# Which buffer slot the prefix's token tiles take, and at which steps two weight units are loaded

## The chip, the cores and the metric

The kernel runs on all 8 cores of one Trainium2 chip. Each core computes its own 256 of the 2048 output rows and sends nothing to the others. The metric is the device time of the slowest core in microseconds (us): 442.13 for the kernel before, the median of three runs that lie between 441.75 and 442.31. Spans and clocks of single cores come from one execution taken by the hardware profiler.

The engines are TensorE (PE, its weight loads PEld), VectorE (DVE), ScalarE (ACT), GpSimd (POOL), and SyncE (SP), on which this kernel issues every DMA. Each runs its own list of instructions in order and waits on semaphores; SP's list is called the queue here, because a DMA whose semaphore has not come holds back every DMA written behind it.

## The reference

One layer of a hybrid encoder: a combined input projection, then two head groups side by side (sliding-window attention with sinks, and gated linear attention with a recurrence over 64-row chunks), an output projection, and a SwiGLU feed-forward network. The change touches the part that feeds the linear attention's state:

```python
def gla_chunk_recurrence(q, k, v, log_a):
    ...
    G = jnp.cumsum(log_a.astype(f32).reshape(B, nc, CHUNK, GLA_HEADS, GLA_DK), axis=2)
    G_tot = G[:, :, -1]
    k_dec = kc * jnp.exp(G_tot[:, :, None] - G)
    dS = jnp.einsum('bnthk,bnthv->nbhkv', k_dec, vc)
    a_chunk = jnp.exp(G_tot).transpose(1, 0, 2, 3)

    def step(S, inp):
        a_c, dS_c = inp
        S = a_c[..., None] * S + dS_c
        return S, S
    ...
u = rms_norm(h, mix_norm_g[l])
proj = u @ w_in[l]
```

A core needs the state S as it stands before its first row, so it sums the decayed outer products of all rows ahead of its own, the prefix.

## The kernel before

A core's rows come in tiles of 128: two own tiles (0 and 1), an edge tile (2, the rows just ahead and the meta tokens), and 15 prefix tiles (3 to 17, the last of them tile 2's rows again in another role). `NR` is 18, `TILES` 2, `PRE` 15 and `TWO` 5. Every prefix tile is loaded twice from memory, once with features on the partitions (`raw_f`, for the products with the key and gate weights) and once with tokens on the partitions (`raw_t`, for the mean square of each row and for the outer products). Matrices are split into a high part and a rest (`_hi`, `_lo`), and each product is made of three matmuls.

The prefix stage is a loop over steps j = 0 to 14, written once for each engine. In step j ACT evacuates the keys of tile j+3, makes gates and decays of the two tiles before it, squares token tile j+4 with a row sum (L528), makes the high part of feature tile j+5 (L519) and of token tile j+3 (`prep_tok`, L548). DVE makes the gate logarithms and decayed keys, turns the row sum into a reciprocal root (L894, L874 to L878), and makes the rests: feature tile j+5 (`prep_lo`, L888), then token tile j+3 (`tok_lo`, L902). In steps 8, 10 and 12 it also makes the rest of one weight unit (`split`, L863 or L861), written last in the step. PE makes the key product of a tile, one turn (L1409), the gate product (L1415), and from step 3 on the outer products of the token tile j (12 matmuls, L1454 to L1456). The very first of them also waits for the attention's mean on DVE (L1005), which stands in DVE's list of step 2 behind the root.

The transfers of the stage are written out in SP's list (L392 to L398): for each tile pi from 5 to 17 the feature tile pi+1 (L343), the token tile pi (L354), and in some steps a weight unit (L335). All are 512 KB.

- A feature load waits until the rest of the tile two before it is made.
- A token load waits for the tile that had its slot before: its squares (`x_sq`), and if it is a prefix tile, its rest (`t_lo_ok`). Tiles 0 to 4 alternate between slots 0 and 1; from tile 5 on there are three slots, handed out by `tok_slot` (L319).
- A weight unit has one of four slots and waits for the rest of the unit four before it (`w_lo_ok`). Six units are loaded in the stage: the units OUT 0, OUT 1 and V2 0 to V2 3, numbers 21 to 26. Number 25 waits for DVE's split of step 8, number 26 for that of step 10. ACT and DVE first touch the units 25 and 26 after the stage's last step.

After the stage come the state, the output projection and the feed-forward network, whose weight units SP streams in the same four slots.

Of the kernel before, what the change touches and what calls it, by code (L numbers as in the profile page):

```python
# [72 lines left out]

FILL = 2
SPLIT_STEPS = (8, 10, 12)


A1_UNITS = KT // 2 + 1
# [33 lines left out]
INDEX = {name: n for n, (name, _, _) in enumerate(UNITS)}  # L112
# [11 lines left out]
def program(nc, sem, dram):  # L124
# [192 lines left out]
    TWO = TILES + 3  # L317

    def tok_slot(pi):  # L319
        return pi % 2 if pi < TWO else (pi - TWO + 2) % 3  # L320

    def tok_value(pi):
        return 16 * sum(tok_slot(i) == tok_slot(pi) for i in range(pi + 1))
# [6 lines left out]
    def sync(sp):  # L330
        def load_unit(n):
            slot, width = n % RAW_SLOTS, UNITS[n][1]
            if n >= RAW_SLOTS:
                sp.wait_ge(w_lo_ok, n - RAW_SLOTS + 1)
            sp.dma_start(raw[slot][:, 0:width], source(n)).then_inc(raw_in[slot], 16)  # L335
# [5 lines left out]
        def load_feat(pi):  # L341
            sp.wait_ge(x_lo_ok, x_count(pi - 2))
            sp.dma_start(raw_f[pi % 2][:, :], x_source(pi, "feat")).then_inc(f_in[pi % 2], 16)  # L343

        def load_tok(pi):
            b = tok_slot(pi)
            before = [i for i in range(pi) if tok_slot(i) == b]
            if before:
                sp.wait_ge(x_sq, before[-1] + 1)
                if before[-1] > TILES:  # L350
                    sp.wait_ge(t_lo_ok, before[-1] - TILES)
            elif b == 2:
                sp.wait_ge(pv_mm, 2 * TILES)
            sp.dma_start(raw_t[b][:, :], x_source(pi, "tok")).then_inc(t_in[b], 16)  # L354
# [28 lines left out]
        for n in range(INDEX["V", 1], INDEX["R", 3] + 1):  # L383
            load_unit(n)
            if n in (INDEX["KZ", 1], INDEX["R", 0]):
                pi = TILES + 1 + (n == INDEX["R", 0])
# [3 lines left out]
        n = INDEX["OUT", 0]  # L390
        load_feat(TWO)
        for pi in range(TWO, NR):  # L392
            if pi + 1 < NR:
                load_feat(pi + 1)
            load_tok(pi)
            if n < INDEX["OUT", 2] and pi % 2:
                load_unit(n)
                n += 1  # L398
        for n in range(INDEX["OUT", 2], INDEX["OUT", 5]):
# [84 lines left out]
    def scalar(act):  # L484
# [3 lines left out]
        def split(count=1, until=None):  # L488

            for n in range(split_next[0], INDEX[until] + 1 if until else split_next[0] + count):  # L490
                name, width, pieces = UNITS[n]
                hi, _ = unit_target(n)
                act.wait_ge(raw_in[n % RAW_SLOTS], 16 * (n // RAW_SLOTS + 1))
                if name[0] != "KZ" and RING_INDEX[name] >= RING:
                    act.wait_ge(w_used, RING_INDEX[name] - RING + 1)
                for o, w, k in pieces:
                    g = unit_gain(n, k)
                    if g is None:
                        e = act.activation(hi[:, o:o + w], raw[n % RAW_SLOTS][:, o:o + w], ACT.Copy)  # L499
                    else:  # L500
                        e = act.activation(hi[:, o:o + w], raw[n % RAW_SLOTS][:, o:o + w], ACT.Copy, scale=g)  # L501
                e.then_inc(w_hi_ok, 1)
                split_next[0] = n + 1
# [203 lines left out]
        for j in range(PRE):  # L707
# [25 lines left out]
            if j in extra:  # L733
                extra[j]()
            if j in SPLIT_STEPS:
                split()
# [111 lines left out]
    def vector(dve):  # L848
        split_next = [0]

        def split(count=1, until=None):

            for n in range(split_next[0], INDEX[until] + 1 if until else split_next[0] + count):
                name, width, pieces = UNITS[n]
                hi, lo = unit_target(n)
                dve.wait_ge(w_hi_ok, n + 1)
                for o, w, k in pieces:
                    c = slice(o, o + w)
                    g = unit_gain(n, k)
                    if g is None:  # L860
                        e = dve.tensor_tensor(lo[:, c], raw[n % RAW_SLOTS][:, c], hi[:, c].bitcast(F32), ALU.subtract)  # L861
                    else:
                        e = dve.scalar_tensor_tensor(out=lo[:, c], in0=raw[n % RAW_SLOTS][:, c], scalar=g,  # L863
                                                     in1=hi[:, c].bitcast(F32), op0=ALU.mult, op1=ALU.subtract)
                e.then_inc(w_lo_ok, 1)
                split_next[0] = n + 1
# [33 lines left out]
        def tok_lo(j):  # L900
            dve.wait_ge(t_hi_ok, j + 1)
            dve.tensor_tensor(t_lo[j % 3][:, :], raw_t[tok_slot(j + TILES + 1)][:, :], t_hi[j % 3][:, :].bitcast(F32),  # L902
                              ALU.subtract).then_inc(t_lo_ok, 1)
# [212 lines left out]
        for j in range(PRE):  # L1116
# [20 lines left out]
            tok_lo(j)  # L1137
            if j in SPLIT_STEPS:
                split()
# [604 lines left out]
    with everything, nc.Block() as block:  # L1744
        @block.sync
        def _(sp):
            sync(sp)

        @block.gpsimd
        def _(pool):  # L1750
            gpsimd(pool)

        @block.scalar
        def _(act):
            scalar(act)

        @block.vector
        def _(dve):
            vector(dve)

        @block.tensor
        def _(pe):
            tensor(pe)
# [110 lines left out]
```

## Time and profile before

| | before |
|---|---|
| median of three runs | 442.13 us (441.75 to 442.31) |
| the profiled execution's own time | 441.4 us |
| its span (slowest core, core 3) | 439.6 us |
| spans of the eight cores | 431.4 to 439.6 us |
| busy share PE / DVE / ACT on core 3 | 91% / 66% / 60% |
| chain that ended last, by engine | PE 61%, DVE 18%, DMA 11%, ACT 4%, issue 3% |
| of it, DMA of prefix token tiles | 3% |

Busy time of an engine is the time in which it has an instruction in execution, and does not tell whether anyone waits for it. The chain that ended last is followed back from the last instruction, at each step to what released it. The metric's time is 1.8 us above the span in the profiled execution (441.4 against 439.6), and the median of the runs is 0.7 us above that execution's time.

### The profile page before, as it was taken

How to read it: one execution, taken by the hardware profiler on the slowest of the kernel's cores; microseconds unless marked ns; L12 is line 12 of the kernel's file. 1: busy time of each engine (PE TensorE's matmuls, PEld its weight loads, DVE VectorE, ACT ScalarE, POOL GpSimd, SP SyncE). 2: the span in 40 equal slices, each digit the busy share in tenths (PEclk: the TensorE clock that was granted, in tenths of full speed). 3: DMA queues.
4: the chain of work that ended last, by engine and by line, in shares of the span. 5: the costliest groups of instructions: out<-in, count | busy, mean ns of one | idle time of the engine just before them, and what ended most of it. 6: DMA issues, size and time to landing. Idle time of an engine off the chain costs nothing.

```text
span 439.6 us, 6102 instructions; the slowest of 8 cores (431.4 to 439.6 us)
## 1 busy us (share of the span) xinstructions
PE 402.1 (91%) x2131; PEld 333.1 (76%) x2131; DVE 288.7 (66%) x609; ACT 264.9 (60%) x524; POOL 7.2 (2%) x16
## 2 busy tenths in 40 slices
PE   3887989995799998999979999999999999999993
PEld 2665777784698887977948888888888889888882
DVE  2546956666799998987776668556565566554324
ACT  4476557886689868955646685645463644643213
POOL 0003200000000000000000000000000000000000
PEclk9998999999699999999999999999999999999999
DMA  6977673034665544313823477646556474576002
GB/s 205 271 215 240 197 215 121 1 143 145 192 204 184 190 182 146 113 41 118 272 90 103 136 242 216 209 147 195 188 152 231 143 262 174 177 257 211 23 0 95
DMA packets 22030, 73.04 MB, mean 166 GB/s; under 512 B 3216, under 2 KB 3440, under 8 KB 22000
## 3 DMA queue, kind: packets, MB, share of 16 engines
q1 hardware_dynamic: 22000, 72.66, 50.7%
q8 instruction: 17, 0.28, 0.3%
q14 instruction: 13, 0.11, 0.1%
HBM read 71.60 MB, written 1.05 MB: 165 GB/s over the span
## 4 chain that ended last, share of the span: by engine, by line
PE 61%; DVE 18%; DMA 11%; ACT 4%; issue 3%; SPq 2%; DVEq 0%; ACTq 0%
PE bank L1662 9%; PE bank L1661 9%; PE bank L1660 9%; PE bank L1717 5%; PE bank L1719 5%; PE bank L1718 5%; DVE wl L863 3%; DMA raw<-w_in 3%; DMA raw_t<-pre_tok 3%; DVE x_lo L902 2%; DMA raw_t<-own_tok 2%; DVE p_lo L888 2%; DMA prev_mask<-first_mask 2%; PE bank L1454 2%; PE bank L1557 1%
## 5 line engine op out<-in xcount | busy, mean ns | idle before, releaser
L863 DVE SCALAR_TENSOR_TENSOR wl<-raw,gains,wh 128x512 fp32r<-128x512 f32 (+2 forms) x144 | 99.8, 751 | 38.2 <-ACT wh L501 38.2
L501 ACT ACTIVATE wh<-raw,gains 128x512 fp32r<-128x512 f32 (+2 forms) x144 | 92.8, 714 | 24.7 <-DMA raw<-w_in 13.6
L1662 PE MATMUL bank<-wl,ht_hi 128*128 128x512 f32 (+1 forms) x192 | 72.8, 379 | 0.0
L1660 PE MATMUL bank<-wh,ht_hi 128*128 128x512 f32 (+1 forms) x192 | 72.3, 376 | 0.0
L1661 PE MATMUL bank<-wh,ht_lo 128*128 128x512 f32 (+1 forms) x192 | 72.0, 375 | 0.0
L1326 PE MATMUL bank<-wh,x_hi 128*128 128x512 f32 (+1 forms) x72 | 30.5, 423 | 13.0 <-DVE wl L863 13.0
L1661 PEld LDWEIGHTS bank<-wh,ht_lo 128*128 128x128 f32 x192 | 36.1, 188 | 7.6
L1660 PEld LDWEIGHTS bank<-wh,ht_hi 128*128 128x128 f32 x192 | 36.1, 188 | 7.0
L1662 PEld LDWEIGHTS bank<-wl,ht_hi 128*128 128x128 f32 x192 | 36.0, 188 | 6.9
L861 DVE TENSOR_TENSOR wl<-raw,wh 128x1024 fp32r<-128x1024 f32 x22 | 26.6, 1223 | 21.7 <-ACT wh L499 21.4
L499 ACT ACTIVATE wh<-raw 128x1024 fp32r<-128x1024 f32 x22 | 22.7, 1056 | 22.6 <-PE bank L1719 17.0
L1297 PE MATMUL bank<-kz_hi,p_hi 128*128 128x272 f32 x120 | 36.0, 300 | 0.1
L1717 PE MATMUL bank<-wh,a_hi 128*128 128x512 f32 x88 | 35.2, 400 | 0.0
L1299 PE MATMUL bank<-kz_hi,p_lo 128*128 128x272 f32 x120 | 34.7, 289 | 0.0
L1719 PE MATMUL bank<-wl,a_hi 128*128 128x512 f32 x88 | 34.7, 394 | 0.0
L1298 PE MATMUL bank<-kz_lo,p_hi 128*128 128x272 f32 x120 | 34.6, 288 | 0.0
L1718 PE MATMUL bank<-wh,a_lo 128*128 128x512 f32 x88 | 34.5, 392 | 0.0
L1454 PE MATMUL bank<-x_hi,kd_hi 128*128 128x512 f32 (+1 forms) x60 | 24.7, 411 | 5.7 <-DVE stat L1005 5.5
L1328 PE MATMUL bank<-wh,x_lo 128*128 128x512 f32 (+1 forms) x72 | 28.8, 400 | 0.0
L1329 PE MATMUL bank<-wl,x_hi 128*128 128x512 f32 (+1 forms) x72 | 28.8, 400 | 0.0
L1326 PEld LDWEIGHTS bank<-wh,x_hi 128*128 128x128 f32 x72 | 14.4, 200 | 18.6 <-DVE wl L863 14.0
L1455 PE MATMUL bank<-x_lo,kd_hi 128*128 128x512 f32 (+1 forms) x60 | 24.3, 404 | 0.0
(220 smaller groups left out, 751.3 us busy)
## 6 DMA issues: line engine op xcount, KB each, us to landing
raw<-w_gu SPq DMA_DIRECT2D x44, 512.0 KB, 4.3
raw<-w_down SPq DMA_DIRECT2D x22, 512.0 KB, 4.8
raw<-w_in SPq DMA_DIRECT2D x19, 512.0 KB, 7.8
raw_f<-pre_feat SPq DMA_DIRECT2D x16, 512.0 KB, 5.1
raw_t<-pre_tok SPq DMA_DIRECT2D x16, 512.0 KB, 5.1
raw<-w_out SPq DMA_DIRECT2D x8, 512.0 KB, 5.3
raw<-w_kz SPq DMA_DIRECT2D x4, 272.0 KB, 3.3
raw_f<-own_feat SPq DMA_DIRECT2D x4, 256.0 KB, 5.9
```

The lines of the kernel that those rows point to most:

```text
L501: e = act.activation(hi[:, o:o + w], raw[n % RAW_SLOTS][:, o:o + w], ACT.Copy, scale=g)
L863: e = dve.scalar_tensor_tensor(out=lo[:, c], in0=raw[n % RAW_SLOTS][:, c], scalar=g, in1=hi[:, c].bitcast(F32), op0=ALU.mult, op1=ALU.subt ...
L1297: pe.matmul(out, hi, w_hi, start=start, stop=False)
L1298: pe.matmul(out, hi, w_lo, start=False, stop=False)
L1299: return pe.matmul(out, lo, w_hi, start=False, stop=stop)
L1326: pe.matmul(bank[:, 0:width], hi, w_hi, start=k == 0, stop=False)
L1660: pe.matmul(bank[:, 0:w], hi, w_hi, start=k == 0, stop=False)
L1661: pe.matmul(bank[:, 0:w], lo, w_hi, start=False, stop=False)
L1662: e = pe.matmul(bank[:, 0:w], hi, w_lo, start=False, stop=k == KT - 1)
L1717: pe.matmul(out, hi, w_hi, start=k == 0, stop=False)
L1718: pe.matmul(out, lo, w_hi, start=False, stop=False)
L1719: return pe.matmul(out, hi, w_lo, start=False, stop=k == HT - 1)
```

## The change

Two edits, both in SP's list and in the function that names a slot.

`tok_slot` counts the three slots the other way round from tile 5 on. Tile 5 keeps slot 2. Tile 6 takes slot 1 where it took 0, tile 7 slot 0 where it took 1, and so on. From tile 8 on the tile that had the slot before is still the one three back. Only for tiles 6 and 7 does it differ: tile 6 follows tile 3 (it followed 4), and tile 7 follows tile 4 (it followed 3).

The weight units of the stage are loaded at the steps pi = 5, 7, 9, 11, 14, 16 and no longer at 5, 7, 9, 11, 13, 15.

```diff
+UNIT_STEPS = (5, 7, 9, 11, 14, 16)
...
     def tok_slot(pi):
-        return pi % 2 if pi < TWO else (pi - TWO + 2) % 3
+        return pi % 2 if pi < TWO else (TWO + 2 - pi) % 3
...
             load_tok(pi)
-            if n < INDEX["OUT", 2] and pi % 2:
+            if pi in UNIT_STEPS:
                 load_unit(n)
                 n += 1
```

The first place is SP's list around the token tiles 6 and 7, before. `raw_f` and `raw_t` with their slot numbers are feature and token tiles, `raw` a weight unit. The token tiles here are tile 6 (in `raw_t0`) and tile 7 (in `raw_t1`).

```order
L354 DMA raw_t2<-pre_tok 128x1024 [waits pv_mm]
L335 DMA raw1<-w_out 128x1024 [waits w_lo_ok]
L343 DMA raw_f1<-pre_feat 128x1024 [waits x_lo_ok]
L354 DMA raw_t0<-pre_tok 128x1024 [waits t_lo_ok,x_sq]
L343 DMA raw_f0<-pre_feat 128x1024 [waits x_lo_ok]
L354 DMA raw_t1<-pre_tok 128x1024 [waits t_lo_ok,x_sq]
L335 DMA raw2<-w_out 128x1024 [waits w_lo_ok]
```

The same place in the changed kernel, whose lines have numbers higher by two:

```order
L356 DMA raw_t2<-pre_tok 128x1024 [waits pv_mm]
L337 DMA raw1<-w_out 128x1024 [waits w_lo_ok]
L345 DMA raw_f1<-pre_feat 128x1024 [waits x_lo_ok]
L356 DMA raw_t1<-pre_tok 128x1024 [waits t_lo_ok,x_sq]
L345 DMA raw_f0<-pre_feat 128x1024 [waits x_lo_ok]
L356 DMA raw_t0<-pre_tok 128x1024 [waits t_lo_ok,x_sq]
L337 DMA raw2<-w_out 128x1024 [waits w_lo_ok]
```

No row has moved; tile 6's slot, and with it the count of `t_lo_ok` that its load waits for, is another: 1 in place of 2, and for tile 7's load 2 in place of 1.

The second place is SP's list from token tile 13 to tile 17, before. Tile 13 is in the first `raw_t1`, tile 14 in the first `raw_t2`, and `raw1<-w_in` and `raw2<-w_in` are the weight units 25 and 26.

```order
L354 DMA raw_t1<-pre_tok 128x1024 [waits t_lo_ok,x_sq]
L335 DMA raw1<-w_in 128x1024 [waits w_lo_ok]
L343 DMA raw_f1<-pre_feat 128x1024 [waits x_lo_ok]
L354 DMA raw_t2<-pre_tok 128x1024 [waits t_lo_ok,x_sq]
L343 DMA raw_f0<-pre_feat 128x1024 [waits x_lo_ok]
L354 DMA raw_t0<-pre_tok 128x1024 [waits t_lo_ok,x_sq]
L335 DMA raw2<-w_in 128x1024 [waits w_lo_ok]
L343 DMA raw_f1<-pre_feat 128x1024 [waits x_lo_ok]
L354 DMA raw_t1<-pre_tok 128x1024 [waits t_lo_ok,x_sq]
L354 DMA raw_t2<-pre_tok 128x1024 [waits t_lo_ok,x_sq]
```

And in the changed kernel, where tile 13 is in the first `raw_t0`:

```order
L356 DMA raw_t0<-pre_tok 128x1024 [waits t_lo_ok,x_sq]
L345 DMA raw_f1<-pre_feat 128x1024 [waits x_lo_ok]
L356 DMA raw_t2<-pre_tok 128x1024 [waits t_lo_ok,x_sq]
L337 DMA raw1<-w_in 128x1024 [waits w_lo_ok]
L345 DMA raw_f0<-pre_feat 128x1024 [waits x_lo_ok]
L356 DMA raw_t1<-pre_tok 128x1024 [waits t_lo_ok,x_sq]
L345 DMA raw_f1<-pre_feat 128x1024 [waits x_lo_ok]
L356 DMA raw_t0<-pre_tok 128x1024 [waits t_lo_ok,x_sq]
L337 DMA raw2<-w_in 128x1024 [waits w_lo_ok]
L356 DMA raw_t2<-pre_tok 128x1024 [waits t_lo_ok,x_sq]
```

Each of the two units has moved behind one more pair of a feature and a token tile. On PE, DVE and ACT no instruction moves; those that touch a token tile name another of the three buffers.

## Rows read from the trace of the kernel before

**Rows 1.** Core 3: busy us PE, PEld, DVE, ACT, POOL (instructions); PEclk, DMA share, GB/s.

```profile
240.00:430.00 190.00, 190.00 (x891) 155.93 (x890) 107.76 (x160) 95.83 (x153) 0.00 (x0) 1.00 0.53 174
```

**Rows 2.** Spans and mean granted TensorE clock of four of the cores.

```profile
core 0: 437.8 us, clock 0.983
...
core 2: 436.4 us, clock 0.976
core 3: 439.6 us, clock 0.986
core 4: 438.2 us, clock 0.976
```

**Rows 3.** Chain of waits, core 3: start us, length us, what.

```profile
102.92 1.14 DVE x_lo L902
104.14 5.15 DMA raw_t<-pre_tok
...
155.70 1.21 DVE wl L863
156.92 0.33 SPq L335
...
158.08 6.80 DMA raw_t<-pre_tok
...
212.72 5.21 DMA raw<-w_out
```

**Rows 4.** Timeline of SP, core 3: start us, us, engine, line, operation, out<-in.

```profile
96.33 0.33 SPq L343 DMA_DIRECT2D raw_f<-pre_feat  x1
...
104.52 0.43 SPq L343 DMA_DIRECT2D raw_f<-pre_feat  x1
105.04 0.37 SPq L354 DMA_DIRECT2D raw_t<-pre_tok  x1
```

**Rows 5.** Timeline of ACT, core 3; in brackets the idle time before, and its releaser.

```profile
105.09 1.05 ACT L548 ACTIVATE x_hi<-raw_t 128x1024 fp32r<-128x1024 f32 x1
109.31 1.06 ACT L528 ACTIVATE squares<-raw_t 128x1024 bf16<-128x1024 f32 x1 [3.17 <-DMA raw_t<-pre_tok]
...
114.23 1.05 ACT L528 ACTIVATE squares<-raw_t 128x1024 bf16<-128x1024 f32 x1
```

**Rows 6.** Timeline of DVE, core 3.

```profile
96.23 1.22 DVE L902 TENSOR_TENSOR x_lo<-raw_t,x_hi 128x1024 fp32r<-128x1024 f32 x1
...
110.50 0.15 DVE L894 TENSOR_SCALAR stat<-stat 128x1 f32<-128x1 f32 x1 [3.24 <-ACT squares L528]
...
119.12 0.29 DVE L921 CAST z_t<-bank 96x128 fp32r<-96x128 f32 x1 [1.67 <-PE bank L1409]
...
122.31 0.43 DVE L929 SCALAR_TENSOR_TENSOR u<-bank,u 128x256 f32<-128x256 f32 x1 [0.34 <-ACT u L568]
...
166.09 0.15 DVE L894 TENSOR_SCALAR stat<-stat 128x1 f32<-128x1 f32 x1 [1.27 <-ACT squares L528]
```

**Rows 7.** Timeline of PE, core 3: the first outer product.

```profile
112.53 0.76 PE L1454 MATMUL bank<-x_hi,kd_hi 128*128 128x512 f32 x1 [5.54 <-DVE stat L1005]
```

**Rows 8.** Core 3, busy time and clock, columns as in rows 1.

```profile
112.00:114.00 2.00, 1.47 (x4) 1.21 (x5) 1.75 (x6) 1.54 (x5) 0.00 (x0) 0.50 0.94 377
```

**Rows 9.** Timeline of DVE, core 5: the wait for PE at this place.

```profile
109.89 0.29 DVE L921 CAST z_t<-bank 96x128 fp32r<-96x128 f32 x1 [1.31 <-PE bank L1409]
```

**Rows 10.** Core 5, busy time and clock, columns as in rows 1.

```profile
105.00:107.00 2.00, 2.00 (x7) 1.52 (x6) 1.67 (x6) 1.52 (x5) 0.00 (x0) 0.50 0.84 242
```

**Rows 11.** Timeline of DVE, core 4: the same two waits.

```profile
110.09 0.15 DVE L894 TENSOR_SCALAR stat<-stat 128x1 f32<-128x1 f32 x1 [2.10 <-ACT squares L528]
...
118.81 0.29 DVE L921 CAST z_t<-bank 96x128 fp32r<-96x128 f32 x1 [1.77 <-PE bank L1409]
```

**Rows 12.** Timeline of DVE, core 0: the first of the two waits.

```profile
109.32 0.15 DVE L894 TENSOR_SCALAR stat<-stat 128x1 f32<-128x1 f32 x1 [2.65 <-ACT squares L528]
```

**Rows 13.** Tile raw_t, core 3: its 18 loads.

```profile
DMA to landing us min/median/max: 3.3/5.3/9.9
```

## The prediction

> **What bounds the kernel now.** I read four views in this order. First the busy time by stretches: from 240 us to 430 us PE is busy for all 190.00 us [rows 1], so nothing that SP does there can move the end. The prefix stage ahead of it is where time can be had. Second the spans of the cores, since the metric is the slowest core: core 3 ends last at 439.6 us, core 4 follows 1.4 us behind, then core 0 and core 2 [rows 2]. Third the chain that ended last: in the prefix stage it twice leaves the engines and runs through a token tile's transfer, once for 5.15 us and once for 6.80 us [rows 3]. Both times the step before the transfer is a DVE instruction and an issue on SP. Fourth the timelines of ACT, DVE and PE around these two transfers, which tell how much of each is really waited for.
>
> The first transfer is that of token tile 6. SP issues it at 104.14 us, just after DVE has made the rest of token tile 4 in step 1 (102.92 + 1.14 = 104.06 us) [rows 3]. ACT is done with its own work at 105.09 + 1.05 = 106.14 us and then waits 3.17 us for the tile [rows 5]. DVE waits 3.24 us for ACT [rows 6], and PE, whose first outer product waits for DVE's attention mean behind that, 5.54 us [rows 7].
>
> The second is that of token tile 14. DVE ends the rest of a token tile at 155.70 us, makes the weight unit's rest until 156.91 us, and only then can SP issue unit 25 (156.92 us), then the feature tile, then token tile 14 at 158.08 us [rows 3]. DVE waits 1.27 us for the squares of that tile [rows 6].
>
> **The change, part by part.** *Slots.* With tile 6 in slot 1 its load waits for tile 3, not tile 4. The rest of token tile 3 is done at 96.23 + 1.22 = 97.45 us [rows 6]. The feature load ahead of it in SP's list was issued at 96.33 us [rows 4], so it holds nothing back. Tile 6 is thus issued at about 97.5 us, 6.6 us sooner. Its first reader is free at 106.14 us, which leaves 8.6 us; the median landing of these tiles is 5.3 us and the longest 9.9 us [rows 13]. At the median all of ACT's 3.17 us goes; at the longest 1.3 us of it stays. I take all of it: **3.17 us**. The rest of DVE's 3.24 us, 0.07 us, stays, since DVE has to wait for the end of the squares in any case.
>
> Tile 7's load now waits for tile 4, which is what tile 6's did, so it goes out at 104.14 us, 0.9 us before its old 105.04 us [rows 4]. The feature load between them goes out earlier too, since the rest that it waits for was made before and only tile 6 stood ahead of it (it went at 104.52 us [rows 4], right behind tile 6). So two transfers that were issued within the same us ahead of tile 7 are out of its way. ACT squares tile 7 at 114.23 us now and at 114.23 - 3.17 = 111.06 us then [rows 5], 6.9 us after the issue: more than the median, less than the longest. I cost this at nothing and keep the other case as a rival.
>
> *The clock behind the first wait.* From 112 us to 114 us PE runs at a granted clock of 0.50, the 1.2 GHz level, after the 5.54 us without work [rows 7, 8]. The 12 outer products take that long that DVE waits another 1.67 us for PE's turn behind them [rows 6]. With the stall gone PE's gap is 5.54 - 3.17 = 2.4 us. Would the clock still fall? The nearest rows are core 5's, where the stall is the shortest of those I read: there the clock still goes to 0.50 [rows 10] and DVE waits 1.31 us for PE [rows 9]. Bounds: the clock stays lost as now, gain 0 (a loss is possible too, if the low stretch falls wholly onto PE's work; the same 1.67 us again would be its size); the clock holds, gain 1.67 us and the 0.34 us that DVE waits in the step behind [rows 6]. I take what is nearest, core 5's wait in place of core 3's: 1.67 - 1.31 = **0.36 us**.
>
> The Trainium skill, "TensorE: Matmul & The Clock Gate", section "HAM oscillation — how this bites in real kernels", says that a wait for a DMA which is long enough lowers PE's clock, so that the next piece of work starts cold. Core 3's rows agree; core 5's show that here a short one is enough. Read as "no DMA wait, no cold start", the rule gives the rival with the higher clock below.
>
> *Unit 25 one step later.* The feature tile and token tile 14 no longer stand behind a unit that waits for DVE's split. Token tile 14 can go as soon as DVE's rest of token tile 11 is done, at 155.70 us in place of 158.08 us: 2.4 us sooner, and with the feature tile alone ahead of it. DVE's wait is 1.27 us, so all of it goes: **1.27 us**. Bounds: 0, if the landing is slower by as much as the issue is sooner, and 1.27 us, since DVE is in front from there on. The unit itself goes out at nearly the same time as before, since DVE's split releases it, and its first reader comes only after the stage's last step, so nothing is paid for it.
>
> *Unit 26 one step later.* The same exchange once more for the feature tile 17 and token tile 16. On core 3 no DVE wait hangs on these, so I cost it at nothing; the unit's first reader, again, comes after the stage's last step, so no loss hangs on it. No instruction is added or removed on any engine, and no DMA: the queues of SP carry the same bytes.
>
> **The sum.** On core 3: 3.17 + 0.36 + 1.27 = 4.80 us, all of it in DVE's list, which has no other long wait between these places; 439.6 - 4.80 = 434.8 us. But then another core ends last. Core 4's waits are 2.10 and 1.77 us [rows 11]: 2.10 - 0.07 + 1.77 - 1.31 = 2.49 us, and I found no DVE wait for token tile 14 there, so 438.2 - 2.5 = 435.7 us. Core 0: 2.65 - 0.07 = 2.58 us for the first wait alone [rows 12], 435.2 us. Core 2 needs to gain only 0.7 us to be level with core 4. The slowest is core 4 at 435.7 us, 3.9 us below 439.6 us. So what the change is worth is set not by the worst stall but by what the next cores lose today.
>
> The profiled execution took 441.4 us, 1.8 us over its span, and the median of the runs is 0.7 us over that. 435.7 + 1.8 + 0.7 = **438.2 us**. Nothing behind the stage should take it back: its steps are released by each other, and PE's work from 240 us on starts as much sooner.
>
> **The rivals.**
> *The clock holds* once the stall is gone. For it speaks that core 3's clock is low behind a gap of 5.54 us [rows 7, 8], and less than half of that gap would be left; against it core 5. Then core 3 gains 3.17 + 1.67 + 0.34 + 1.27 = 6.45 us (433.2 us), core 4 2.03 + 1.77 = 3.80 us (434.4 us), and the metric is 434.4 + 2.5 = 436.9 us. The Trainium skill's rule on the clock, above, is on this side.
> *Half of it*: the slowest cores of an execution are slow by other waits than these, or tile 6 lands late on some. Core 4's gain is then about half its 2.5 us and core 3's at least as large: 438.2 - 1.25 = 437.0 us, and 439.5 us for the metric.
> *Absorbed*: at 212.72 us the chain goes through the transfer of an output unit for 5.21 us [rows 3], so the weight stream is waited for there. If its transfers were bound by what memory delivers, and not by the release of their slots, the earlier start would be waited out. Against it: the transfer follows a DVE split directly. Time: 442.1 us.
> *The stall moves on to tile 7, slower.* Tile 7 now has 6.9 us from issue to reader where it had 114.23 - 105.04 = 9.2 us. If it lands after 9.9 us, the stall is 3.0 us: core 3 still gains 4.80 - 3.0 = 1.8 us, core 4 loses 0.5 us, the slowest is 438.7 us and the metric 441.2 us. It decides for slower from a landing of 6.9 + 4.80 = 11.7 us on, and at 13 us the stall is 6.1 us: core 3 at 439.6 + 1.3 = 440.9 us, the metric 443.4 us. Against it: none of the 18 loads took over 9.9 us, and this one has fewer ahead of it than tile 6's had, which took 5.15 us.
>
> **How the numbers follow.** The forecast has 0.50, the clock that holds 0.22, half of it 0.15, absorbed or a stall of 3 us at tile 7 together 0.09, the slower one 0.04. A measurement of this kernel can tell about 0.2%, or 0.9 us, from no change. Faster by more than that means below 441.2 us: 0.50 + 0.22 + 0.15, and a little of the next, 0.88. Within it 0.08, slower 0.04. The range goes down to 436.0 us (the clock holds, and core 4 gains in the step behind too, with the runs' spread) and up to 440.5 us (less than half of it); what is left out is some 0.15.
>
> **What would show it.** On every core the issue of token tile 6 directly after DVE's first rest of a token tile, and no wait of ACT for it; its wait before the squares in step 2 gone, DVE's down to about 0.1 us. PE's gap before the first outer product shorter by as much, and PE's clock behind it either 1.0 or still 0.5 for a while, with DVE's wait for the turn at 0 or near 1.3 us. Token tile 14 issued ahead of unit 25, and no DVE wait for its squares. The prediction is wrong if ACT waits for tile 7 instead, if the low clock behind the gap lasts as long as it did, or if the cores' spans fall by less than their own stalls.

## The result, and the profile after

The changed kernel takes 437.39 us (median of 4 runs), beside 442.22 us for the kernel before (4 runs, 441.75 to 442.69). The ratio is 0.9878, 95% interval 0.9843 to 0.9912: 1.2% faster, between 3.9 and 6.9 us. One run of the changed kernel, of 447.86 us, had one die disturbed; the ratios, here and below, leave such runs out, the medians keep them (without it this one is 437.37 us). Forecast were 438.2 us, 436.0 to 440.5.

The page of the profiled execution first: the span, the granted clock in 40 slices, and the shares of the chain that ended last.

```profile
span 435.6 us, 6102 instructions; the slowest of 8 cores (427.3 to 435.6 us)
...
PEclk9999898999899999999999999999999999999999
...
PE 64%; DVE 17%; DMA 8%; ACT 5%; issue 4%; SPq 1%; DVEq 0%; ACTq 0%
```

The cores, span and mean granted clock, as in [rows 2]:

```profile
core 0: 432.9 us, clock 0.987
...
core 2: 434.3 us, clock 0.988
core 3: 432.7 us, clock 0.979
core 4: 432.1 us, clock 0.988
...
core 6: 435.6 us, clock 0.982
```

Core 3 is 6.9 us shorter than in [rows 2], core 4 6.1 us. But another core ends last, and it was not among those that the prediction had looked at: core 6. Its whole stage was reached later. One mark in DVE's list, which the change does not touch, is its first sigmoid instruction of step 1. Core 6, before:

```profile
101.71 0.76 DVE L1020 TENSOR_SCALAR mix<-rg 128x512 f32<-128x512 f32 x2
```

and after:

```profile
106.83 0.76 DVE L1022 TENSOR_SCALAR mix<-rg 128x512 f32<-128x512 f32 x2
```

The changed kernel has issued tile 6's load by then, so the mark alone does not tell whether the change made core 6 late. Token tile 5's load does: it stands ahead of tile 6's in SP's list and is the same in both kernels. Core 6, before and after:

```profile
92.14 0.43 SPq L354 DMA_DIRECT2D raw_t<-pre_tok  x1
```

```profile
97.22 0.43 SPq L356 DMA_DIRECT2D raw_t<-pre_tok  x1
```

It is 5.08 us later as well, and from it to the mark it is 9.57 to 9.61 us on all 8 cores of both kernels. So 5.1 us of core 6's span came from before the change's first instruction, and nothing of the change shows ahead of the mark. In the two executions the cores reach the mark 7.8 and 10.5 us apart (95.05 to 102.89 us before, 96.37 to 106.83 us after). To take that out, each core is measured, in all that follows, from this mark to its end. The mean over the 8 cores, in us, in three pieces (mark to PE's first outer product; to the start of the last one; to the end of the span):

| kernel | to first | first to last | to the end | mark to end (cores) |
|---|---|---|---|---|
| before | 9.12 | 92.23 | 234.62 | 335.98 (333.99 to 337.44) |
| after | 7.09 | 89.54 | 234.27 | 330.90 (328.77 to 332.76) |

The gain is 5.08 us: 2.03 us ahead of the first outer product and 2.69 us in the rest of the stage; the last 0.35 us is no more than what this piece moves from one run of the same kernel to the next. By core it is 5.28 us on core 3 (forecast 4.80), 5.17 us on core 4 (forecast 2.49), 5.9 us on core 0; the least is 2.7 us on core 2, the most 6.6 us on core 7.

Now the places of the prediction, on core 3. SP's timeline (columns as in [rows 4]), tile 6 first, unit 25 below:

```profile
94.71 0.33 SPq L345 DMA_DIRECT2D raw_f<-pre_feat  x1
95.91 0.33 SPq L356 DMA_DIRECT2D raw_t<-pre_tok  x1
...
99.41 0.33 SPq L345 DMA_DIRECT2D raw_f<-pre_feat  x1
...
102.51 0.33 SPq L356 DMA_DIRECT2D raw_t<-pre_tok  x1
...
149.27 0.33 SPq L345 DMA_DIRECT2D raw_f<-pre_feat  x1
...
150.47 0.33 SPq L356 DMA_DIRECT2D raw_t<-pre_tok  x1
...
151.60 0.33 SPq L337 DMA_DIRECT2D raw<-w_in  x1
```

Tile 6 is the line of 95.91 us and tile 7 that of 102.51 us; before, the two went within 0.9 us of each other [rows 3, 4]. Token tile 14, at 150.47 us, now stands ahead of unit 25, at 151.60 us; before, it stood 1.16 us behind it [rows 3]. ACT and DVE, columns as in [rows 5], ACT first:

```profile
103.48 1.05 ACT L550 ACTIVATE x_hi<-raw_t 128x1024 fp32r<-128x1024 f32 x1
104.43 1.05 ACT L530 ACTIVATE squares<-raw_t 128x1024 bf16<-128x1024 f32 x1
...
109.34 1.05 ACT L530 ACTIVATE squares<-raw_t 128x1024 bf16<-128x1024 f32 x1
```

```profile
94.60 1.22 DVE L904 TENSOR_TENSOR x_lo<-raw_t,x_hi 128x1024 fp32r<-128x1024 f32 x1
...
105.60 0.15 DVE L896 TENSOR_SCALAR stat<-stat 128x1 f32<-128x1 f32 x1
...
113.73 0.29 DVE L923 CAST z_t<-bank 96x128 fp32r<-96x128 f32 x1 [1.17 <-PE bank L1411]
```

The rest made at 94.60 + 1.22 = 95.82 us lets tile 6 go at 95.91 us. The squares of tiles 6 and 7 (104.43 and 109.34 us) have no bracket at all where [rows 5] had 3.17 us, and DVE's wait of 3.24 us [rows 6] is gone with it. No ACT wait for a token tile is left in the stage on any of the 8 cores. PE's gap before the first outer product is 1.21 us, in place of 5.54 us [rows 7]:

```profile
107.64 0.76 PE L1456 MATMUL bank<-x_hi,kd_hi 128*128 128x512 f32 x1 [1.21 <-DVE stat L1007]
```

DVE's wait for PE's turn, 1.67 us in [rows 6], is still there on this core, at 1.17 us. Here core 3 alone would tell the story wrongly: on 6 of the 8 cores the wait is gone. Core 4 has none where [rows 11] had 1.77 us:

```profile
107.01 0.15 DVE L896 TENSOR_SCALAR stat<-stat 128x1 f32<-128x1 f32 x1
...
113.88 0.29 DVE L923 CAST z_t<-bank 96x128 fp32r<-96x128 f32 x1
```

Tile raw_t on core 3, as in [rows 13]: its loads did not get slower.

```profile
DMA to landing us min/median/max: 3.5/5.3/9.1
```

### The profile page after: what moved, and what is told of

Its sections match the earlier page's. It is cut to its first block, busy times and chain, and to the rows that moved or that the text cites. A ratio compares the mean times of both kernels' runs of the same rounds, so it can differ in the third digit from the quotient of the medians.

```text
span 435.6 us, 6102 instructions; the slowest of 8 cores (427.3 to 435.6 us)
## 1 busy us (share of the span) xinstructions
PE 404.4 (93%) x2131; PEld 336.3 (77%) x2131; DVE 288.3 (66%) x609; ACT 264.9 (61%) x524; POOL 7.1 (2%) x16
## 4 chain that ended last, share of the span: by engine, by line
PE 64%; DVE 17%; DMA 8%; ACT 5%; issue 4%; SPq 1%; DVEq 0%; ACTq 0%
PE bank L1664 10%; PE bank L1663 9%; PE bank L1662 9%; PE bank L1719 5%; PE bank L1721 5%; PE bank L1720 5%; DMA raw<-w_in 4%; DVE wl L865 3%; DVE x_lo L904 2%; DMA raw_t<-own_tok 2%; DVE p_lo L890 2%; DMA prev_mask<-first_mask 2%; PE bank L1559 2%; PE bank L1561 2%; PE bank L1560 2%
## 5 line engine op out<-in xcount | busy, mean ns | idle before, releaser
L1328 PE MATMUL bank<-wh,x_hi 128*128 128x512 f32 (+1 forms) x72 | 31.7, 440 | 14.2 <-DVE wl L865 14.2
L1331 PE MATMUL bank<-wl,x_hi 128*128 128x512 f32 (+1 forms) x72 | 30.1, 418 | 0.0
L1330 PE MATMUL bank<-wh,x_lo 128*128 128x512 f32 (+1 forms) x72 | 30.0, 417 | 0.0
L813 ACT ACTIVATE a_hi<-bank 128x512 fp32r<-128x512 f32 (+1 forms) x12 | 6.1, 560 | 32.7 <-PE bank L1675 32.7
```

The costliest lines, as they stand in the source:

```text
L1328: pe.matmul(bank[:, 0:width], hi, w_hi, start=k == 0, stop=False)
```

## The experiments

There are twelve experiments: nine kernels, one of them twice, and the changed kernel twice more. Each was timed beside the kernel before on the same chip, and a ratio is to that; its times there have medians of 441.48, 442.36 and 440.93 us. Four experiments have a single run and no ratio. All are read by the measure of the table above; "before" there is 335.98 us and "after" 330.90 us from mark to end.

### Each part alone: e1_slots and e2_units

The slots as changed, the units at the odd steps as before:

```diff
-UNIT_STEPS = (5, 7, 9, 11, 14, 16)
+UNIT_STEPS = (5, 7, 9, 11, 13, 15)
```

> Only the slots are changed; the weight units stay at the steps 5, 7, 9, 11, 13, 15. Theory (the wait of token tile 6's load for tile 4 is what cost, with the low clock behind it): 437.5 to 438.5 us, ACT's wait before the squares of tile 6 gone on all cores (1.4 to 3.2 us before), and the wait for tile 14 still there (ACT up to 2.2 us, DVE 0 to 1.3 us). Counted from PE's turn of step 3 (the one behind the 2.0 us gap) to the end of the span, a core needs 4.3 to 5.0 us less than before on the mean, the changed kernel 5.1 us less. Rival (the two edits share the gain about equally, because they clear the same queue): about 440 us, 2.5 us less.

Measured: 437.38 us, ratio 0.9914 (0.9883 to 0.9944); mark to first outer product 7.09 us, first to last 91.26, mark to end 333.11: a gain of 2.87 us. The wait for tile 6 is gone on all cores. ACT waits for tile 14 on all eight (0.82 to 3.17 us), and on three DVE waits behind it. The time lies in the range expected, but of the 4.3 to 5.0 us that a core was to gain only 2.87 us came: the theory missed in size, and the rival's 2.5 us is nearer. Core 0, SP's timeline:

```profile
151.47 0.33 SPq L337 DMA_DIRECT2D raw<-w_in  x1
152.20 0.33 SPq L345 DMA_DIRECT2D raw_f<-pre_feat  x1
152.64 0.36 SPq L356 DMA_DIRECT2D raw_t<-pre_tok  x1
```

and its timeline of DVE:

```profile
161.62 0.15 DVE L896 TENSOR_SCALAR stat<-stat 128x1 f32<-128x1 f32 x1 [2.26 <-ACT squares L530]
```

The unit goes first, two loads stand behind it within 1.2 us, and DVE waits 2.26 us for the squares of the token tile. In the changed kernel this bracket is on no core.

The other half: the slots as before, units 25 and 26 at steps 14 and 16.

```diff
-        return pi % 2 if pi < TWO else (TWO + 2 - pi) % 3
+        return pi % 2 if pi < TWO else (pi - TWO + 2) % 3
```

> Only the weight units' steps are changed (5, 7, 9, 11, 14, 16); the slots count as before. Theory: the wait for tile 14 goes, on DVE 0 to 1.3 us by the core, 0.5 us on the mean, so 441.4 to 442.2 us, hardly to be told from before; the first wait (tile 6) and the low clock stay as they were. Rival (the units' place frees the whole queue): 440 us or less.

Measured: 439.54 us, ratio 0.9960 (0.9939 to 0.9982); 9.18, 90.98 and 334.47 us: a gain of 1.51 us, of which 1.25 us is between the first and the last outer product. The clock's part in that is 0.09 us (DVE's wait for PE's turn has a mean of 1.56 us here and 1.65 us before), so the units are worth some 1.1 to 1.2 us. Here too the theory missed: 0.5 us and 441.4 to 442.2 us were expected, and the time is the rival's, though not its mechanism, since the first wait stays. DVE's brackets for the squares of token tiles 14 and 16 come to only 0.5 us before, in the mean over the cores. The first wait stands on all cores, as long as 3.93 us on core 5 (ACT's timeline):

```profile
109.79 1.06 ACT L530 ACTIVATE squares<-raw_t 128x1024 bf16<-128x1024 f32 x1 [3.93 <-DMA raw_t<-pre_tok]
```

What follows: 2.87 + 1.51 = 4.4 us of the 5.08 us, so the parts hardly depend on each other (the rest is no more than the last piece or the clock moves between single executions); the slots are the larger part. e1_slots gives the units the same size from the other side: it needs 1.72 us more than the changed kernel between the outer products, of which 0.61 us are its longer waits for PE's turn and the step behind, leaving 1.1 us. Where the 0.6 us without a name come from shows in core 4, which has no DVE wait for token tile 14 in either kernel. In e1_slots ACT waits for the tile there,

```profile
158.03 1.06 ACT L530 ACTIVATE squares<-raw_t 128x1024 bf16<-128x1024 f32 x1 [0.93 <-DMA raw_t<-pre_tok]
```

and DVE, between the rest of one tile and the next, needs 161.44 - 156.13 = 5.31 us,

```profile
156.13 1.21 DVE L904 TENSOR_TENSOR x_lo<-raw_t,x_hi 128x1024 fp32r<-128x1024 f32 x1
...
161.44 1.23 DVE L890 TENSOR_TENSOR p_lo<-raw_f,p_hi 128x1024 fp32r<-128x1024 f32 x1 [0.19 <-ACT p_hi L521]
```

while the same two places of the changed kernel, on the same core, are 161.22 - 156.31 = 4.91 us apart:

```profile
156.31 1.21 DVE L904 TENSOR_TENSOR x_lo<-raw_t,x_hi 128x1024 fp32r<-128x1024 f32 x1
...
161.22 1.21 DVE L890 TENSOR_TENSOR p_lo<-raw_f,p_hi 128x1024 fp32r<-128x1024 f32 x1
```

So a wait of 0.9 us on ACT comes through as 0.4 us on DVE, none of it as a bracket for the squares. From first to last outer product core 4 needs 89.94 us in e1_slots and 89.13 us after, 0.8 us, and there are two such places (units 25 and 26): at the second, where ACT waits 0.84 us for tile 16, the same two instructions of DVE are 6.37 us apart in e1_slots and 6.05 us after.

The same holds on every core. Over three executions of the changed kernel a core takes 89.16 us from first to last outer product in the mean where DVE does not wait for PE's turn, and 90.79 us where it does. Beside that, each of the eight cores of e1_slots takes longer by the sum of ACT's two waits for tiles 14 and 16, less 1.0 to 1.2 us. So of each such wait about 0.5 us is room and the rest is paid, whatever name it has on DVE. The two waits have a sum of 2.14 us in the mean in e1_slots and of 2.17 us before, which makes 1.1 us in both.

### The changed kernel twice more: e3_after_again and e12_after_third

> The changed kernel itself once more, on the same chip as the others of this call: 437.4 us, 4 to 6 us below before. Theory (the gain lies in the prefix stage, on every core): from PE's turn of step 3 to the end of the span 5 us less than before on the mean of the cores. Rival (part of the 4.8 us is which core happened to start late): the span of the slowest core moves by less, 2 to 3 us, while the other cores' spans lie as before.

> The changed kernel itself, as the yardstick of the other runs of this call: 5 to 6 us below before on the same chip, and from the first to the last outer product 89.2 us on the cores where DVE does not wait for PE's turn, 90.6 to 91.1 us on the others.

Measured: 435.44 us, ratio 0.9867 (0.9836 to 0.9897), mark to end 330.87; and 436.13 us, ratio 0.9882 (0.9848 to 0.9915), mark to end 331.66. By these ratios the gain is 5.9 and 5.2 us. What they add is how often the low clock falls on the outer products. In the profiled executions DVE waits for PE's turn, by 1.17 to 1.32 us, on 2 cores after, on 3 in e3_after_again and on 4 in e12_after_third: 9 of 24, a mean of 0.49 us, in place of 8 of 8 and 1.65 us (1.31 to 2.15) before. From first to last outer product a core that waits takes 90.5 to 91.1 us, and one that doesn't takes 89.1 to 89.2 us.

The low clock can fall behind the gap, while PE is already at work. Core 2 of the changed kernel, busy time and clock, columns as in [rows 1]:

```profile
108.00:110.00 2.00, 1.37 (x6) 1.19 (x7) 1.81 (x7) 1.44 (x4) 0.00 (x0) 1.00 1.00 330
110.00:112.00 2.00, 2.00 (x7) 1.58 (x6) 1.71 (x6) 1.52 (x5) 0.00 (x0) 0.53 0.86 178
```

Core 0, whose gap before the first outer product was as long (2.25 us, core 2's 2.26 us):

```profile
110.00:112.00 2.00, 2.00 (x10) 1.65 (x9) 1.65 (x5) 1.94 (x6) 0.00 (x0) 1.00 0.48 172
```

PE is busy in all 2.00 us in both; one core runs at 0.53, 7 matmuls, and the other at 1.00, 10 matmuls. On three more cores of the changed kernel the clock went low too, but ahead of the outer products. Core 4:

```profile
104.50:108.00 3.50, 3.36 (x15) 3.39 (x16) 3.32 (x9) 2.88 (x6) 0.00 (x0) 0.51 0.89 300
```

```profile
109.05 0.47 PE L1456 MATMUL bank<-x_hi,kd_hi 128*128 128x512 f32 x1 [0.75 <-DVE stat L1007]
```

Here the clock fell as PE came out of its gap of 2.00 us ahead of the turn, and was back by the first outer product. PE's work in between took longer, so that the gap ahead of the outer product is 0.75 us and not 2.25 us, and it cost DVE no wait. The short gaps, 0.74 to 0.99 us, are thus what the low clock left, not what brought it down. Over the three executions it is 9 cores on which the outer products run at the low clock (gaps of 1.2 to 2.3 us ahead of them), 7 like core 4, and 8 of 24 on which the clock held all through.

### Holding the clock: e4_after_fill, e11_fill_again, e5_before_fill

If PE's gaps bring the clock down, matmuls that nobody reads, put into the gaps, should hold it. They are added work and change no output; they go to a bank that is free there, eight ahead of PE's turn of step 3 and eight ahead of the first outer product.

```diff
+        def fill(count):
+            flat = kz_hi[:, :, :].rearrange("p k c -> p (k c)")
+            pe.wait_ge(att_ok, TILES)
+            for _ in range(count):
+                pe.matmul(B[4][:, :], flat[:, 0:P], flat[:, 0:512], start=True, stop=True)
...
+                if k == KT // 2 and n == 5:
+                    fill(8)
...
+            if j == 3:
+                fill(8)
```

> The changed kernel with 16 extra matmuls of 512 columns on PE, whose results nobody reads: 8 ahead of the turn of step 3, where PE waits 2.0 us, and 8 ahead of the first outer product, where it waits 0.8 to 2.3 us. Theory (the clock falls because of these gaps, and where it fell DVE waited 0 to 1.3 us for PE): the clock holds on all cores from 95 to 120 us, DVE's wait at its turned gate values is 0 on all, the metric is 0 to 1 us lower, 436.4 to 437.4 us. Rival (the added work only delays PE): 0.5 to 1 us slower, because the gap in front of the first outer product is shorter than the 1.7 us of work put in.

> The changed kernel with the 8 + 8 unread matmuls once more, beside the changed kernel itself in this call, to tell the two apart. Theory (the fall of the clock in the first gap costs 1.5 us of DVE's time on every core on which it hits, and it hits about half of the cores; the slowest core is one of those as often as not): 0.5 to 1.2 us less than the changed kernel beside it, on the median. Rival (the slowest core is set by how late it reaches the prefix stage, so that the clock does not show in the metric): within 0.4 us of it.

Measured: 434.62 us, ratio 0.9853 (0.9821 to 0.9886); and 435.11 us, ratio 0.9856 (0.9823 to 0.9890). First to last 89.19 and 89.14 us, mark to end 330.15 and 330.45. PE of core 0 in e4_after_fill:

```profile
104.04 0.29 PE L1411 MATMUL bank<-cst,z_s 128*96 128x128 f32 x1 [0.18 <-DVE u L931]
...
106.05 1.98 PE L1466 MATMUL bank<-kz_hi 128*128 128x512 f32 x8
...
108.47 0.47 PE L1456 MATMUL bank<-x_hi,kd_hi 128*128 128x512 f32 x1 [0.45 <-DVE stat L1007]
```

Eight unread matmuls in 1.98 us leave 0.45 us of a gap that was 2.25 us, and they end before the outer product could start. Behind it:

```profile
110.00:112.00 2.00, 2.00 (x13) 1.75 (x12) 1.86 (x6) 1.51 (x5) 0.00 (x0) 1.00 0.52 127
```

The clock held here on 16 of 16 cores of the two runs and DVE waited for PE's turn on none; of the 24 cores without them the clock fell on 16 and DVE waited on 9. That the low clock comes from the gaps is thus shown. Against the changed kernel beside it (e3_after_again, e12_after_third) the two are 0.6 and 1.1 us quicker by the ratios, 0.7 and 1.2 us by the mark to end. Each alone is within its interval; both say the same, and the size is near that of the wait that went (0.49 and 0.66 us in the mean over the cores, and the step behind). These are the lowest ratios of all that ran.

The same in the kernel before, with eight and ten:

> The kernel before, with 18 extra matmuls of 512 columns whose results nobody reads: 8 ahead of PE's turn of step 3 and 10 ahead of the first outer product. The wait for token tile 6 stays, only the low clock is to be taken away. Theory (wait and clock are two terms): ACT still waits 1.4 to 3.9 us for tile 6, PE's clock holds or falls late, DVE's wait for PE's turn (1.1 to 2.2 us before) goes to 0 on most cores, and from the first outer product to the last one a core needs 90.7 us on the mean, where before needs 92.2 and the changed kernel with a held clock 89.2. Metric 1 to 1.8 us under before. Rival (the clock term is small, the wait is all): 92 us and no change of the metric.

Measured: 441.99 us beside 442.36 us, ratio 0.9996 (0.9969 to 1.0024). The theory missed: of the 1 to 1.8 us expected under the kernel before the times show nothing. By the measure it is 334.51 us from mark to end, 1.47 us less, 0.88 us of it between the outer products. The clock held on 4 of 8 cores only. DVE and PE, core 0:

```profile
111.43 0.15 DVE L894 TENSOR_SCALAR stat<-stat 128x1 f32<-128x1 f32 x1 [1.91 <-ACT squares L528]
...
119.71 0.29 DVE L921 CAST z_t<-bank 96x128 fp32r<-96x128 f32 x1 [1.33 <-PE bank L1409]
```

```profile
109.07 2.44 PE L1464 MATMUL bank<-kz_hi 128*128 128x512 f32 x10
...
113.47 0.47 PE L1454 MATMUL bank<-x_hi,kd_hi 128*128 128x512 f32 x1 [1.96 <-DVE stat L1005]
```

The wait for tile 6 is there (DVE's is 1.47 to 2.80 us by core), and behind the ten matmuls 1.96 us of the gap are left. By core the rest of the gap is 1.51 to 2.83 us. The clock fell with 1.80, 1.96, 2.06 and 2.83 us left and held with 1.51, 1.58, 1.74 and, once, 2.68 us, so a shorter rest helps without deciding it. As long as the tile is late, ten matmuls don't close the gap; with the slots changed, eight do.

### Which gap: e9_fill_turn_only and e10_fill_outer_only

Both start from e4_after_fill. The first leaves out the eight ahead of the first outer product:

```diff
-            if j == 3:
-                fill(8)
```

> The changed kernel with only the 8 unread matmuls ahead of PE's turn of step 3 (its 2.0 us gap). Theory (both gaps together bring the clock down): it holds on all or nearly all cores, as one gap of 2.3 us alone is left; 89.2 us from the first to the last outer product on all but one or two. Rival (the gap ahead of the first outer product is the one that counts): it falls on three or more cores and DVE waits 1.2 to 1.3 us there.

Measured: a single run, 434.32 us; mark to end 331.40, first to last 90.35 us. The theory missed: with the gap ahead of the first outer product open, the clock fell on 6 of 8 cores, with DVE waits of 1.26 to 1.33 us. Core 0:

```profile
110.00:112.00 2.00, 2.00 (x6) 1.54 (x5) 1.88 (x6) 1.49 (x5) 0.00 (x0) 0.50 0.90 248
```

The second leaves out the eight ahead of PE's turn of step 3:

```diff
-                if k == KT // 2 and n == 5:
-                    fill(8)
```

> The changed kernel with only the 8 unread matmuls ahead of the first outer product (its gap of 0.8 to 2.3 us). Theory (both gaps together bring the clock down): it holds on all or nearly all cores, 89.2 us on all but one or two. Rival (the gap ahead of the turn counts, since on several cores of the kernel before the clock fell right behind it): it falls on three or more cores.

Measured: a single run, 435.99 us; mark to end 331.00. The theory missed again. The clock fell on 3 of 8 cores, now ahead of the outer products, so that the unread matmuls run at the low level and push them back by 0.95 us; behind that DVE waits 0.57 to 0.62 us. Core 0, where the eight take 2.71 us and not 1.98:

```profile
109.03 2.71 PE L1466 MATMUL bank<-kz_hi 128*128 128x512 f32 x8
```

Either gap by itself can bring the clock down, the one ahead of the first outer product more often in these two single runs; both have to be filled. Filling only that ahead of the turn saves nothing, since the other gap alone brings the clock down where it costs.

### Making the first wait again: e6_tile6_wait

The changed kernel, but tile 6's load waits for the rest of token tile 4, as before, by the count of that semaphore:

```diff
+            if pi == TWO + 1:
+                sp.wait_ge(t_lo_ok, 2)
             load_tok(pi)
```

> The changed kernel, slots and unit steps as in it, but token tile 6's load waits once more for the rest of token tile 4, as before. Theory (the semaphore count is the cause, not which slot holds which tile): ACT's wait of 1.4 us or more before the squares of tile 6 is back on every core, and from DVE's first sigmoid step (step 1) to the first outer product a core needs 8.7 us or more again (before 9.1 on the mean, changed kernel 7.1). Rival (the slot numbers matter, for instance through what else lies in flight): 7.1 us stays.

Measured: a single run, 441.17 us; mark to first outer product 9.36 us, first to last 91.52, mark to end 335.01, which is 4.1 us more than after. Core 4, the load on SP and the reader on ACT:

```profile
105.21 0.33 SPq L358 DMA_DIRECT2D raw_t<-pre_tok  x1
```

```profile
110.37 1.06 ACT L532 ACTIVATE squares<-raw_t 128x1024 bf16<-128x1024 f32 x1 [3.15 <-DMA raw_t<-pre_tok]
```

The feature load behind it went at 105.58 us and tile 7 at 106.11 us: the wait stands in the middle of an in-order list, and all that is behind it is late too. ACT waits are back on all 8 cores (1.40 to 3.43 us), and with them DVE's wait for PE's turn, on all 8, with a mean of 2.09 us. The slots are those of the changed kernel here, so it is the issue of this one tile, not the numbers of the slots, that causes the first term, and it decides most of the second too.

### Tile 7 held back: e8_tile7_behind

The rival that the stall moves on to tile 7 had not come about. Here it is forced: units 22 and 23 are issued directly ahead of tile 7's load, behind its wait.

```diff
+            if pi == TWO + 2:
+                sp.wait_ge(x_sq, 5)
+                sp.wait_ge(t_lo_ok, 2)
+                load_unit(n)
+                load_unit(n + 1)
+                n += 2
...
-UNIT_STEPS = (5, 7, 9, 11, 14, 16)
+UNIT_STEPS = (5, 11, 14, 16)
```

> The changed kernel with the two weight units 22 and 23 issued directly ahead of token tile 7's load, after the wait for tile 4. This is the fourth rival of the prediction made real: tile 7's landing is pushed back by two transfers of 512 KB. Theory (tile 7 has 6.9 us from issue to reader, lands after some 4 to 5 us by itself, and each transfer ahead adds 1.2 to 1.5 us and 0.4 us of issue): landing 7.5 to 9 us after the wait, so that ACT waits 0.5 to 2 us before the squares of tile 7 on every core, and from the first to the last outer product a core needs 0.3 to 2 us more than 89.2 us. Rival (the room is ample): no wait, 89.2 us stays.

Measured: a single run, 439.58 us; first to last 90.19 us, mark to end 331.13. Core 1, SP and ACT:

```profile
107.09 0.33 SPq L337 DMA_DIRECT2D raw<-w_out  x1
107.46 0.43 SPq L337 DMA_DIRECT2D raw<-w_in  x1
107.99 0.37 SPq L356 DMA_DIRECT2D raw_t<-pre_tok  x1
```

```profile
116.64 1.06 ACT L536 ACTIVATE squares<-raw_t 128x1024 bf16<-128x1024 f32 x1 [2.62 <-DMA raw_t<-pre_tok]
```

ACT waits before the squares of tile 7 on 7 of 8 cores, 0.39 to 2.62 us; the tile of core 1 took 8.65 us from issue to reader. DVE's waits for this tile have a mean of 0.94 us, of which 0.65 us show from first to last; its waits for PE's turn behind them are fewer (0.17 us in place of 0.31 us). The rival's mechanism is real, but it needs two units in the way; with the feature load alone ahead of it tile 7 had its 6.9 us, as forecast, and DVE waited for it on none of 24 cores.

### Units behind the stage: e7_units_late

If units at steps 13 and 15 are in the way, is it better to load units 25 and 26 behind the last token tile?

```diff
-UNIT_STEPS = (5, 7, 9, 11, 14, 16)
+UNIT_STEPS = (5, 7, 9, 11)
```

The loop that loads the output units behind the stage then begins with unit 25.

> The changed kernel with the weight units 25 and 26 loaded behind the last token tile, so that no unit stands ahead of a late tile at all. Theory (where a unit stands behind the tile that was late, it costs nothing more): same as the changed kernel within 0.2%, 89.2 us from the first to the last outer product where the clock held, no wait of ACT or DVE for the units afterwards. Rival (the later the units, the later the output projection starts): 1 us or more slower between the last outer product and the feed-forward part (36.6 us on the mean in the changed kernel).

Measured: 437.67 us, ratio 0.9914 (0.9891 to 0.9937); first to last 89.79 us, mark to end 331.57. Both pieces lie within what three runs of the changed kernel gave (89.54 to 89.98; 330.87 to 331.66). Nobody waits for the two units. From the last outer product to the end it is 234.7 us, beside 234.0 to 234.6 us for the changed kernel, so the rival's 1 us is not there. The ratio is 0.3 to 0.5% above those of the changed kernel, with intervals that overlap, so later is not better, and whether it is worse stays open.

## Why the prediction was right, and where its steps were not

The time was within the range and 0.8 us under the forecast, but two of its terms, the clock's and the units', were too small, and the way from core 3's gain to the metric was wrong. The forecast gain of 3.9 us stands beside 5.4, 5.9 and 5.2 us by the three ratios of the changed kernel.

- **Slots, 3.17 us on core 3.** Right. The issue follows the first rest directly, no wait of ACT for tile 6 is left, and putting the wait back (e6_tile6_wait) brings the stall back on every core. On the mean of the cores it is worth 2.03 us, since core 3 had the longest wait of all: DVE's before had a mean of 1.98 us.
- **The clock term, 0.36 us.** That PE's gaps bring the clock down was right, the size was not. Nor was it the gap with the stall alone: before, on five of the eight cores (0, 1, 2, 4, 5), the clock fell within 1 us behind the gap of 2.0 us ahead of PE's turn, before that stall began. I took core 5's wait of 1.31 us [rows 9] as what cores 3 and 4 would keep. Measured is 0.49 us in the mean over 24 cores: 15 keep nothing and 9 keep about 1.3 us. From the 1.65 us before, that is 1.16 us, and 0.2 us more from the step behind, whose 0.34 us mostly go with it. The step that failed is the choice of "what is nearest": core 5's row stood for something that happens or doesn't, and DVE had still waited 1.48 us for the tile before it. The rival in which the clock holds, which I had given 0.22, was right on 8 of 24 cores, and in its price on 7 more, where the clock fell ahead of the outer products and cost nothing.
- The Trainium skill, "TensorE: Matmul & The Clock Gate", section "HAM oscillation — how this bites in real kernels", puts the cold start to a long wait for a DMA. Read as I did for the rival, without such a wait there would be none. The trace differs: no such wait was left, and the clock still fell on 16 of 24 cores, 9 of them on the outer products, behind gaps of 2.0 and of 1.2 to 2.3 us in which PE waited for DVE; the measurement decides. That filling the gap with matmuls whose result is not used holds the clock, the trace shows on 16 of 16 cores.
- **Unit 25, 1.27 us, and unit 26, nothing.** The order on SP is as predicted and core 3's wait of 1.27 us is gone. But on the cores where DVE had no named wait I costed the two at nothing ("no DVE wait for token tile 14 there", "no DVE wait hangs on these"). By e1_slots and e2_units the two are worth 1.1 us in the mean, where the named waits give 0.5 us. The other 0.6 us are waits on ACT that reach DVE as a stretched chain: on core 4, costed at nothing, ACT had waited 0.96 us for tile 14 and 0.66 us for tile 16 before, and on all eight cores of e1_slots the time follows ACT's two waits. The step that failed is to count only brackets for the tile's squares on DVE.
- **The slowest core, 435.7 us.** Wrong in its cause, close by chance. I had core 4 end last with a gain of 2.49 us; it gained 5.17 us from mark to end and ended at 432.1 us. With the two terms above the gains of cores 3 and 4 are nearly the same: core 3 lost its larger stall and core 4 its clock and its small waits. Over all cores they differ, from 2.7 us (core 2, on which the clock fell again) to 6.6 us (core 7). That core 6 then ended at 435.6 us is how late it came to the mark in that execution (106.83 us). So the correction from 4.80 to 3.9 us was not the right one: the metric fell by about what a mean core gained, 5.08 us, beside some 5.4 us by the ratio.
- **Nothing given back.** Right within what can be told: from the last outer product to the end it is 234.27 us after and 234.62 us before. The rivals *absorbed* and *half of it* fell with it.
- **Tile 7.** The rival on the other side didn't come about; what it would take was seen in e8_tile7_behind.

The parts add up. Over the three executions of the changed kernel the mean from mark to end is 331.14 us, 4.84 us less than before: 2.03 us (tile 6's wait), 1.16 + 0.21 = 1.37 us (the clock and the step behind), 1.1 us (the units) make 4.5 us, and 0.35 us lie behind the last outer product, where single runs differ by that much (233.96 to 234.59 us for this kernel), so that I can't put them to a cause.

## What to carry to other kernels

In a list that one queue works off in order, look at each load for which release it waits and what stands behind it: a slot order that lets the next load wait for the older of two readers moved one issue by 6.6 us and took a stall off every core, and two units that each waited for another engine's split cost the tiles behind them their start. A small wait on an engine upstream is to be counted even where the engine behind it shows no wait for it: of each of ACT's waits here all but about 0.5 us came through. A term that depends on something that happens or doesn't, like the clock here, is to be read on every core, and given as a share of cores times a size, not as the one nearest row. And where each core has its own stalls, compare cores from a mark ahead of the change: the spans alone told that another core had become the slowest, and not that it had come there 5 us late.

## What the runs showed of the hardware

- A single gap of 2.0 us on PE (e10_fill_outer_only, 3 of 8 cores) or of 2.3 us (e9_fill_turn_only, 6 of 8) was enough for its clock to go to 1.2 GHz (granted 0.50 to 0.53), and the fall could come when PE had been busy again for some time: core 2's first outer product starts at 108.63 us and the clock is at 1.00 until 110 us. Whether it lies on work that matters differs from core to core and from run to run at the same gap.
- Sixteen unread matmuls of 128x512, 1.98 us for each eight at the full level, cost no time where they lay in gaps and held the clock on 16 of 16 cores; eight of them in one gap alone did not.
- A tile's load issued within 1 us behind two others of 512 KB landed after 6.0 to 8.6 us by core (tile 7 in e8_tile7_behind); with no load issued in the 3 us ahead of it, the same load took 3.5 to 6.1 us in three executions of the changed kernel.
- The cores reach the same instruction (the mark) 6.0 to 10.5 us apart in the fourteen profiled executions, and which core is late changes with the execution: core 6 was at the mark at 101.71 us in one and at 106.83 us in the other.
